# A decoder layer on one core: chunk states of the linear attention by a scan, and an output projection ordered by token tile

**Trace summary.** One profiled execution on the slowest core, in us unless ns is written; L12 is line 12 of the kernel. 1 busy time (PEld: TensorE's weight loads), 2 busy tenths in 40 slices (PEclk: granted clock), 3 DMA queues, 4 the chain that ended last, 5 costly groups with the idle time before them and its releaser, 6 DMA issues. The chain is left out here.

```text
span 1330.4 us, 18352 instructions
## 1 busy us (share of the span) xinstructions
PE 1104.6 (83%) x6365; PEld 911.5 (69%) x6365; DVE 851.2 (64%) x1099; ACT 551.8 (41%) x667; POOL 291.5 (22%) x209
## 2 busy tenths in 40 slices
PE   0699999589546568888884999748999999999995
PEld 0589999579325235556563998747888888888884
DVE  0750299847678745656553323455989888889882
ACT  2221211133530323334333101214778777777871
POOL 3111122100520000000000000003254444555442
PEclk9999999789668557989998999957999999999997
DMA  5301111110100025555525402327998999977642
GB/s 146 104 9 32 46 35 48 32 51 1 52 11 3 17 76 155 154 176 166 152 84 195 142 1 111 158 88 292 377 391 318 340 392 391 342 222 226 196 117 40
DMA packets 98849, 195.89 MB, mean 147 GB/s; under 512 B 18523, under 2 KB 76224, under 8 KB 86476
## 3 DMA queue, kind: packets, MB, share of 16 engines
q1 hardware_dynamic: 88348, 162.81, 35.0%
q0 software_dynamic: 7776, 27.99, 8.1%
q10 hardware_dynamic: 2656, 4.19, 0.9%
HBM read 209.12 MB, written 23.89 MB: 175 GB/s over the span
## 5 line engine op out<-in xcount | busy, mean ns | idle before, releaser
L2127 PE MATMUL ps<-low,hgT_hi 128*128 128x512 f32 x352 | 138.8, 394 | 0.0
L202 PE MATMUL ps<-hT_hi,wz_hi 128*128 128x352 f32 x384 | 127.1, 331 | 0.0
L202 PE MATMUL ps<-hT_hi,wz_lo 128*128 128x352 f32 x384 | 125.4, 327 | 0.0
L202 PE MATMUL ps<-hT_lo,wz_hi 128*128 128x352 f32 x384 | 125.0, 325 | 0.0
L2046 DVE TENSOR_TENSOR low<-wg,wg_hi 128x2048 fp32r<-128x2048 f32 x44 | 100.6, 2287 | 8.1 <-PE ps L2128 5.7
L2065 DVE TENSOR_TENSOR low<-wd,wd_hi 128x2048 fp32r<-128x2048 f32 x44 | 99.1, 2286 | 2.0 <-ACT wd_hi L1979 1.9
L2056 DVE TENSOR_TENSOR low<-wu,wu_hi 128x2048 fp32r<-128x2048 f32 x44 | 98.9, 2286 | 0.6 <-ACT wu_hi L1973 0.6
L1933 POOL DMA_INDIRECT out_y_rows<-yo,scol x22 | 55.1, 2505 | 197.2 <-ACT yo L1996 176.5
L379 ACT COPY Z<-ps 128x352 f32<-128x352 f32 x48 | 21.8, 453 | 170.2 <-PE ps L202 170.2
L202 PE MATMUL ps<-wo_hi,mix_hi 128*128 128x256 f32 (+1 forms) x288 | 81.9, 284 | 12.2 <-DVE mix_lo L1547 12.2
L459 DVE SCALAR_TENSOR_TENSOR Z<-Z,tapT 128x1023 f32<-128x1023 f32 (+29 forms) x60 | 89.9, 1540 | 2.3
(11 more groups left out here) (429 smaller groups left out, 2724.5 us busy)
## 6 DMA issues: line engine op xcount, KB each, us to landing
wg<-in_exp_w_gate SPq DMA_DIRECT2D x44, 1024.0 KB
wu<-in_exp_w_up SPq DMA_DIRECT2D x44, 1024.0 KB
wd<-in_exp_w_down SPq DMA_DIRECT2D x44, 1024.0 KB
kpg<-in_cache_k SPq DMA_DIRECT2D x128, 128.0 KB, 2.1
vpg<-in_cache_v SPq DMA_DIRECT2D x128, 128.0 KB, 2.4
wz<-in_w_in SPq DMA_DIRECT2D x16, 512.0 KB, 4.2
out_y_rows<-x SPq DMA_DIRECT2D x9, 512.0 KB, 2.6
wo<-in_w_out SPq DMA_DIRECT2D x4, 1024.0 KB, 6.4
```

What stands on the lines that cost most here:

```text
L202: i = e.matmul(out, a, b, start=(k == n == 0), stop=(k == len(pairs) - 1 and n == 2))
L2127: e.matmul(ps[:, 2 * b + n, :], hgT_hi[:, k, :], low(b, c)[:, k - c * KC // 2, :], start=False, stop=False)
```

**Starting point.**

| what | us |
|---|---|
| median of 3 runs | 1338.15 |
| lowest of 3 runs | 1336.35 |
| highest of 3 runs | 2758.18 |
| profiled execution | 1332.33 |
| its span, first to last instruction | 1330.4 |
| busy in it: PE, PEld | 1104.6, 911.5 |
| busy in it: DVE, ACT, POOL | 851.2, 551.8, 291.5 |

**Task.**

```
S_new = exp(b_last) * S + einsum('sd,se->de', k * exp(b_last - b), v)   # per head, per chunk
o     = einsum('td,de->te', q * exp(b), S) + einsum('ts,se->te', A, v)  # A: causal scores with decay
o     = rms_norm(o, g) * silu(gate)                                     # over the 64 channels of a head
x     = x + mix @ w_out
g_logits, e_logits = rms_norm(x, norm2_g) @ (wg, we) + biases           # then top_k, softmax, experts
```

**Change tried.**

**Linear attention.** The states are 64 columns wide for each pair of heads, without the empty blocks. The products keys x values of all eight chunks go to two banks of PSUM ahead of the chunks. DVE scales them (`KV`), and a scan over the chunks, for all 64x64 elements side by side, makes every state at once. `keep` holds the decays that the scan multiplies by, with 0 at each first chunk. The chunk loop then has scores, masks and two groups of products. Pooling differences and products are moved behind the chunks; KE is made ahead of QE; the gate's silu and the masks of the sample values are moved ahead. The norm has tokens on partitions: sums of squares by head come out as [tokens, heads], so root and reciprocal work on 128x32 elements, and a product with the identity spreads the result over channels again.

```
+ for t in range(NT - 1):                 # PE, ahead of the chunks; H = 4 heads
+     e.wait_ge(ket_out, t + 1)
+     for h in range(H):
+         i = e.matmul(ps[o:o + HD, 6 + c, HD * t:HD * t + HD], keT[:, t, h * HD:h * HD + HD], m.V[:, t, h * HD:h * HD + HD], ...)
...
+ for c in range(2):                      # DVE
+     i = e.tensor_tensor(KV[:, c], ps[:, 6 + c, :].rearrange("p (t e) -> p e t", e=HD), e_dlm[...], ALU.mult)
+ for c in range(2):
+     e.tensor_tensor_scan(flat(Sall), flat(keep), flat(KV), 0.0, ALU.mult, ALU.add)
+ for c in range(2):
+     i = e.tensor_tensor(Ssc[:, c, 1:].rearrange("p t e -> p e t"), Sall[:, c, :, 0:NT - 2], e_mid[...], ALU.mult)
+ i.then_inc(s_sc, 1)
...
+ for h in range(H if t else 0):          # PE, chunk t; the sample tile: 8 products of 4 columns for each head
+     e.matmul(ps[o:o + HD, 4 + b, c * P:c * P + P], Ssc[o:o + HD, c, t, :], QE[o:o + HD, c, toks(t)], ...)
...
+ i = e.matmul(ps[0:rows_of(t), 7, H * t + 2 * c:H * t + 2 * c + 2], sq[:, c, toks(t)], m.headmean[:, 0:P:HD], ...)
+ e.activation(std[:, 0:NT - 1, :], ps[:, 7, 0:H * (NT - 1)]..., ACT.Sqrt, bias=m.eps[:, :])
+ e.reciprocal(rec[:, 0:NT - 1, :], std[:, 0:NT - 1, :])
+ i = e.matmul(ps[HD * j:HD * j + HD, n, ...], rec[0:r, t, 2 * c + j:2 * c + j + 1].broadcast_to([r, HD]), m.ident[0:r, 0:r], ...)
+ e.tensor_tensor(m.mixT[:, c, w0:w1], QE[:, c, w0:w1], ps[:, n, 0:w1 - w0], ALU.mult)
```

```
+ e.wait_ge(k_tr, N)                      # SP, end of fox
+ e.dma_start(m.wo0[:], m.w_out[0].rearrange("(k p) n -> p k n", p=P)[:, :, 0:D // 2]).then_inc(m.wo_in[0], 16)
...
+ order = [(0, 0), (1, 0), (0, 1), (1, 1)] + [(t, h) for t in range(2, NT) for h in range(2)]
+ for t in range(2, NT):                  # PE; first: order[0:4], turn(0)
+     product(t, 0)
+     if t == 2:
+         logits(0)
+     turn(t - 1)
+     product(t, 1)
+     logits(t - 1)
...
+ if t == NT - 1:                         # DVE, same loop; EARLY = 7
+     logits(t - 2)
+     select(e, m, 0, EARLY)
+ add(t, 0)
+ turned(t - 1)
+ if t + 2 < NT:
+     low_mix(t + 2)
+ norm(t - 1)
+ add(t, 1)
```

```
+ for k in range(C2):
+     e.tensor_scalar(oh_pos[:, k], m.pos_id[:], pos[:, k:k + 1], None, ALU.is_equal).then_inc(pos_done, 1)
...
+ i = e.matmul(ps[:, 7, 0:2 * SLOT_TILES], oh_pos[0:r, k, :], oh_gate[0:r, k].rearrange("p c n -> p (c n)"), ...)
```

More of the change, by code:

```diff
@@ L633, in tiles @@
                     x[:, :, SEQ:TOK].rearrange("p c (n t) -> p c n t", t=DEC_L))
-        GLA_NORMS = [(ZQ, m.gla_g[:, 0:1]), (ZQ + 1, m.gla_g[:, 1:2])]
-        norm_steps = [(z, g, n) for z, g in GLA_NORMS for n in range(NCH)]
         cols = lambda n: slice(n * CH, (n + 1) * CH)
[L640 to L664, removed]
+        toks = lambda t: slice(t * P, t * P + rows_of(t))
         with nc.Block() as block:
@@ L937, in _ @@
+                e.wait_ge(ss_out, 1)
+                for t in range(NT):
+                    e.wait_ge(n_sq, t + 1)
+                    for c in range(2):
+                        i = e.matmul(ps[0:rows_of(t), 7, H * t + 2 * c:H * t + 2 * c + 2], sq[:, c, toks(t)], m.headmean[:, 0:P:HD],
+                                     start=True, stop=True, skip_group_check=True)
+                i.then_inc(n_ms, 1)
+                e.wait_ge(a_out, NT)
                 e.wait_ge(p_diff, 1)
@@ new lines, in _ @@
+                e.memset(m.logits[:], 0.0)
+                e.tensor_scalar(m.choice.prio[:], m.exp_id[:], -1.0, float(NE), ALU.mult, ALU.add)
+                e.tensor_tensor(m.wr[:], m.wr[:], m.g2[:].unsqueeze(2).broadcast_to([P, KC, NG + NE]), ALU.mult)
+                low_wo(1, 1)
+                add(0, 0)
+                for c in range(2, CH):
+                    low_wo(1, c)
+                low_mix(2)
+                add(1, 0)
+                add(0, 1)
+                low_mix(3)
+                add(1, 1)
@@ L1628, in _ @@
-                logits(NT - 1)
+                for t, h in order[0:4]:
+                    product(t, h)
+                turn(0)
+                for t in range(2, NT):
+                    product(t, 0)
[4 more added lines that the diff above has]
+                    logits(t - 1)
+                turn(NT - 1)
+                logits(NT - 1)
+                e.wait_ge(m.oh_done, 2)
+                both = m.choice.both
@@ L1631, in load_gate @@
+                for n, count in ((1, m.ones), (0, m.tail)):
+                    to = ps[:, n, 0:NT * NE].rearrange("p (n t) -> p n t", t=NT)
+                    e.matmul(to[:, :, 0:NT - 1], count[:], both[:, :, 0:NT - 1], start=True, stop=True)
+                    i = e.matmul(to[:, :, NT - 1], count[0:NS, :], both[0:NS, :, NT - 1], start=True, stop=True)
+                i.then_inc(m.cnt_mm, 1)
 def load_gate(e, m, x, c, cond=None):
```

711 lines of the change are left out of this document (366 added, 345 removed).

**Forecast.** Linear attention had no engine full, its chunks a PE-DVE-PE ring; the projection was PE-bound with waits at both ends. Savings 26.9 + 28.7 + 1.4 = 57.0 took 1332.33 to 1275.3; with 5.8 for the median, 1281, range 1256 to 1304.

**After the run.** The kernel now needs 4.7% less time.

| | us |
|---|---|
| before, median of 4 runs | 1337.25 |
| changed, median of 4 runs | 1272.15 (1270.10 to 1279.89) |
| ratio | 0.9525, 95% interval 0.9483 to 0.9568 |
| forecast | 1281, range 1256 to 1304 |

The account below looks back on a forecast made before the run.

Parts of the forecast that it names:

- Step 1: Linear attention, DVE: keep 1.6, scaled sample states 1.2 and KE 2.35 us, done at 383.1.
- Step 2: Linear attention, PE: transposes 4.9, scores of two chunks 1.2, 64 keys x values passes 4.6 us, done at 393.8.
- Step 3: Linear attention, DVE ahead of the chunk loop: KV 2.2, two scans 2.5, scaled states Ssc 2.0 us, done at 400.5.
- Step 3, the wait: Linear attention: PE waits once, 6 to 7 us, for the scaled states, with nothing else queued that could run.
- Step 4: Linear attention, chunks 1 to 7: 2.0 us each in place of 3.69, 14, plus 1.8 for a low clock at the start.
- Step 5: Linear attention, sample tile: 64 passes 6.0 us (4.2 upper clock, 8.5 full price), values x scores 0.6, done at 422.9.
- Step 6: End of linear attention: sums of squares 7.8, pooling 5.6, root and reciprocal 0.4, spread 5.2, last product 0.3; ends 442.2.
- upper clock throughout: Rival, linear attention and projection start: PE waits less and keeps the upper clock, 8.7 us less, 1272; chance 0.18.
- the prefetch: Output projection: first half of w_out already loaded at the block's start, so PE starts at 722.5 instead of 729.59.
- Lower clock throughout the attention: Rival, linear attention: lower clock from the transposes on, doubled passes about 26 us, stage saves 1, total 1307; chance 0.14.
- projection at the lower clock: Rival, output projection: products stay at the lower clock, 4.8 us more each, 85 for 18, total 1366; chance 0.02.
- Late weights: Rival, output projection: first half of w_out not there at the block's start, PE starts as before, +7, 1288; chance 0.04.

**Why the prediction was right, and where its sizes were off.**

**The sum.** By medians nearly all of the miss lies in the linear attention: 34.7 against 26.9, while projection and routing together gave 30.6, with what the experts lost taken off, against 30.1. In the profile two errors of opposite sign stand against each other: the three stages gained 7.2 more than forecast, softmax attention and experts lost 11.4 that no step had, and so the profiled execution took 1279.89 where the sum said 1275.3. The 5.8 added for the median of before over its profiled execution rested on three runs; over thirteen runs the median was 1334.97, which is 2.6 above it.

**Linear attention, step by step.** Its size was short: 26.9 forecast, 34.7 measured alone, 32.8 in the profile (128.8 to 96.0).

- Step 1 (DVE up to KE, 5.2): 378.6 to 383.5, 4.9. Right.
- Step 2, the term that was mis-sized most: keys x values at 0.074 a pass, 4.6. It took 2.2, at 0.031 a pass at the upper level. The price came from the distance between two groups in a chunk. By the single records the passes of that group go in pairs 0.109 apart, 0.055 a pass, and the rest of the 0.074 is gaps at the group's ends; besides, they stream 128 columns each and keys x values 64, which go in pairs 0.058 apart. The scores took 2.0 instead of 1.2, at the lower level. Transposes 5.1, right.
- Step 3: KV 1.3 in place of 2.2, scans 2.3 (2.5 taken), scaled states 1.7 (2.0). KV, 0.65 for each strided read of PSUM, is at the lower bound.
- Step 3, the wait: one wait of 6 to 7 us with nothing queued that could run. That was wrong: the products for the new sample states and scores run in it, and it shows as 0.95 and 1.62.
- Step 4: 14.5 for the chunks against 15.8. Period 1.81 against 2.0; the slow start, two chunks at 3.2, cost 2.8 and not 1.8.
- Step 5: 4.6 against 6.6. The 4.2 and 8.5 that were its bounds do not follow from the 0.216 they name: half of it, for half as many columns, makes 64 passes 6.9, and 3.5 at the upper level. They took 4.14, the first two thirds at the upper level.
- Step 6: sums, pooling and spread 417.8 to 436.8, 19.0 against 19.3; the sums at 0.20, the lower level, as taken.

Three stretches of the timelines share the gain of 33: from DVE's reciprocal to the transposes 7.4 (12.4 to 5.0, earlier keys), from there to the first sample pass 8.8 (38.3 to 29.5, states and chunks), and from there to the end 16.8 (40.5 to 23.7, with the pooling moved in). Of these only the norm was taken back by a run; how the scan and the earlier keys share the rest is read from the timelines and not tested.

All in all the stage ended at 436.8 in this execution and not at 442.2, and at 433 to 436 in others. The median hit that of the rival "upper clock throughout" (1272) by accident: two chunks and the sums of squares ran at half pace in the profile, as the forecast had it. So the stage is shorter than forecast because its passes and its wait were cheaper, and not because the clock was higher.

**The rule weighed against the row.** At the upper level a pass with 128 columns costs 0.112 by the single records (the sums of squares with the pooling ahead; the mean of 0.109 has the narrower sample tile in it) and one with 64 columns 0.058 within one head. So 64 passes of the narrow states would cost 3.7 and 32 of the wide 3.6. The Trainium skill ("TensorE: Matmul & The Clock Gate", section on LDWEIGHTS) says that the time goes by the columns, and the trace agrees as long as the passes stay in one head. With the heads in turn a pass costs 0.031, as two loads go side by side, and the sum of single loads is no longer the time; there the measurement decides. The same page (section "Part 3: Packing small matmuls — row/col tiling") says that a load overlaps a running product only when the row groups differ; the products keys x values have weights of 128 rows, so all row groups, and differ only in the half of the columns, and yet their loads start 0.004 apart in pairs and cost 0.031. Here, too, the measurement decides. The 0.216 of the earlier trace rows was the price at the lower level: successive passes there start 0.213 apart, nearly twice 0.112.

**Output projection.** Forecast 139.5 by the landmarks of the table, measured 139.3. First product after 3.6 us as forecast; the prefetch, priced at 7.1 of this, is worth 7.1 by the median and 6.0 by the stage; the choice for two tiles takes 5.0 (5.2 forecast). The slow start was 4.8 us at half pace, 2.4 lost, as taken. Products by token tile and the turned row were not taken back one by one.

**Routing.** 22.4 against 23.5 forecast: 2.5 gained, within the bounds. The pieces and the gate table do not hold PE until the rows arrive: behind the gate table PE waits another 1.50 for the gathered rows. No run takes the pieces or the table back.

**What no step had.** The experts' longer products, some 4 us lost by the place of the buffers: the change declares the tables of the choice further out, which shifts what comes behind. I looked for the cost of instructions and waits, and not for that of addresses. The projection and the routing gained 31.4 up to the first expert matmul (168.2 and 24.9 against 139.3 and 22.4); about 4 of it goes back there. The 30.6 of the kernel with the old attention is a difference of medians, and the profiled execution of before was some 5 us below its own.

**The softmax attention.** Its windows:

Before:

```profile
469.40:718.70 249.30, 208.31 (x1464) 136.40 (x1464) 133.23 (x360) 85.93 (x195) 3.03 (x7) 0.87 0.46 137
```

Changed:

```profile
437.10:692.90 255.80, 215.24 (x1464) 139.26 (x1464) 133.40 (x360) 87.22 (x196) 3.04 (x7) 0.84 0.48 142
```

With the added products:

```profile
434.40:682.00 247.60, 206.84 (x1464) 135.83 (x1464) 133.20 (x360) 87.16 (x196) 3.04 (x7) 0.87 0.50 146
```

DVE's work is the same to 0.3 us; PE's busy time and the clock differ (0.87, 0.84, 0.87). The +6.5 of the profiled execution is this one stretch and not the load behind it; the profiled execution being the longest of four fits. What sets the clock in it was not found.

**The rivals.** Lower clock throughout the attention, and projection at the lower clock: the windows (0.98 over the chunks from 404.6, 0.94 over the projection) refute both, though the transposes, the scores, two chunks and the sums of squares did run at 0.50. Late weights: refuted by the start at 3.6.

**What to carry to other kernels.**

Price a group of small matmuls by single passes of the same shape at a known clock, and not by the distance between two groups: the gaps, the columns streamed and the pairing of passes made the largest wrong term here. Look at what stands in front of a wide step before crediting the step: the old norm's chain was hardly longer than its replacement, and its late start was, by the timelines, another's work. And when a change adds tables, compare the pace of untouched inner loops in both traces; 1% there was as much as a whole edit elsewhere.

**What the runs showed of the hardware.**

- The start of buffers in SBUF changed the pace of 512-column matmuls by up to 1% (products of 24 at 5.52 and 5.60 us, or 5.58 and 5.61), reproduced in both directions, with the experts at 417.8 to 419.0 or 422.4 to 423.8 (420.1 where the added products also spared their slow start).
- Passes with 64-column weights that lie in the same half of the array started 0.058 us apart; where successive products lay in different halves they went in pairs, 0.007 apart within a pair and a pair every 0.058 (0.031 a pass on the mean). Both at the upper level.
- Products that nobody reads, put into a wait of 4 us, let the real ones behind them start at the upper level (1.00 against 0.50 in the first window), worth 1 to 2 us in the projection.
